# Two buffers for the bf16 copy of the routed rows, and the copies moved behind the normalisers' copy

### What does this kernel compute?

```python
h = modulate(rmsnorm(x, norm1_g), sh1, sc1)
u_a, v_a, q, k, v, gates = split(h @ w_in)
y_a = chunk_gmlp(gelu(u_a), gelu(v_a), ...)               # stage 1
y_b = window_gqa(rope_2d(q), rope_2d(k), v, k_ctx, v_ctx, sink)   # 16 heads, 128-token blocks,
                       # keys: 3 blocks + 256 context; p / (sum p + exp(sink - m))
g_a, g_b = split(sigmoid(gates + b_merge_gate))
x = x + g1 * ((g_a * (y_a @ w_proj_a) + g_b * (y_b @ w_proj_b)) @ w_out)
h2 = modulate(rmsnorm(x, norm2_g), sh2, sc2)
aff = softmax(h2 @ w_router)                              # end of stage 2
x = x + g2 * expert_choice_ffn(h2, ...)                   # stages 3 and 4: 512 rows for each of 16 experts
return rmsnorm(x, final_g)                                # stage 5
```

### What does the change do?

`h2b` gets two buffers, one for each tile of the block, placed in the space of `hTc` (the normalised context rows, which only the first steps of the stage read). The copies leave `pool_h2` for a function of their own, which runs at o = 2 and 3, where `pool_rden` of o = 1 is already done; the stores go from o = 2, 3 to o = 4, 5, behind three loads of the merge, and each buffer has its own semaphore. One VectorE semaphore of stage 3 is folded into another.

```diff
--- before.py
+++ after.py
@@ -681,7 +681,7 @@
         s_x1, s_sq, s_h2, s_hp, s_hb = (sem("x1_ready"), sem("x1_squared"), sem("h2_scaled"),
                                                sem("h2_ready"), sem("h2_bf16"))
         s_h2t, s_rmx, s_rx, s_lg = sem("h2T_ready"), sem("route_max"), sem("route_exp"), sem("aff_ready")
-        s_h2st, s_rb = sem("h2_stored"), sem("rden_broadcast")
+        s_h2st, s_rb = [sem("h2_%d_stored" % i) for i in range(2)], sem("rden_broadcast")
         s_acc, s_aff = [sem("acc%d_stored" % i) for i in range(2)], [sem("aff%d_stored" % i) for i in range(2)]
         with ExitStack() as ph:
             hTr = sb(ph, "hTr", [128, 3, 8, 256], BF16)
@@ -705,7 +705,6 @@
             xres = sb(ph, "xres", [128, 2, D])
             h2f = sb(ph, "h2f", [128, 2, D])
             junk = sb(ph, "junk", [128, D], BF16)
-            h2b = sb(ph, "h2b", [128, D], BF16)
             wr = sb(ph, "wr", [128, 8, NE])
             sink = sb(ph, "sink", [128, 16])
             nsink = sb(ph, "nsink", [128, 16])
@@ -720,6 +719,7 @@
             lg = sb(ph, "lg", [128, 2, NE])
             lg2 = sb(ph, "lg2", [128, 2, NE])
             h2T = g1_bc[:].rearrange("p (k c) -> p k c", k=8)
+            h2b = hTc[:].rearrange("p (j k) c -> p j (k c)", j=2)
 
             GEND = 32 * (NM + 2)
             OFF_P = {1: ("kv", 0), 4: ("q", 0), 6: ("q", 1), 8: ("KT", 0), 12: ("QT", 0)}
@@ -827,12 +827,12 @@
                     m, t = F - 1, g // 16 + 3
                     if o == 2 and 0 <= F - 3 < NM:
                         sp_aff(2 * (F - 3) + 1)
-                    if o in (2, 3) and 0 <= F - 2 < NM:
-                        i = 2 * (F - 2) + o - 2
-                        sp.wait_ge(s_hb, i + 1)
-                        sp.dma_start(out=h2_d[rows(i), :], in_=h2b[:]).then_inc(s_h2st, 16)
                     if o in (1, 2, 3) and 0 <= m < NM:
                         sp_ma(4 * m + o - 1)
+                    if o in (4, 5) and 0 <= F - 2 < NM:
+                        i = 2 * (F - 2) + o - 4
+                        sp.wait_ge(s_hb, i + 1)
+                        sp.dma_start(out=h2_d[rows(i), :], in_=h2b[:, i % 2, :]).then_inc(s_h2st[i % 2], 16)
                     if o == 8 and 0 <= m < NM:
                         sp_ma(4 * m + 3)
                     if o in (6, 7) and 0 <= m < NM:
@@ -1337,10 +1337,15 @@
                 i = 2 * m + j
                 pool.wait_ge(s_h2, i + 1)
                 pool.tensor_tensor(out=h2f[:, j, :], in0=h2f[:, j, :], in1=B2_bc[:], op=ALU.add).then_inc(s_hp, 1)
+
+            def pool_h2b(m, j):
+                i = 2 * m + j
                 pool.wait_ge(s_hp, i + 1)
-                if i >= 1:
-                    pool.wait_ge(s_h2st, 16 * i)
-                pool.tensor_copy(out=h2b[:], in_=h2f[:, j, :]).then_inc(s_hb, 1)
+                if i == 0:
+                    pool.wait_ge(s_pd, done2("kvc", 1))
+                if m >= 1:
+                    pool.wait_ge(s_h2st[j], 16 * m)
+                pool.tensor_copy(out=h2b[:, j, :], in_=h2f[:, j, :]).then_inc(s_hb, 1)
 
             def pool_wout(k):
                 pool.wait_ge(s_wol[k % 2], 16 * (k // 2 + 1))
@@ -1380,6 +1385,8 @@
                         pool_h2(F - 1, 0)
                     if 0 <= F - 2 < NM and o == 0:
                         pool_h2(F - 2, 1)
+                    if 0 <= F - 2 < NM and o in (2, 3):
+                        pool_h2b(F - 2, o - 2)
                 pool_cast_to(3 * NE)
 
             stage2_sp()
@@ -1388,7 +1395,7 @@
             stage2_dve()
             stage2_pool()
             end2 = [(s_pd, len(seq2)), (s_rx, 2 * NM), (s_lg, 4 * NM), (s_hb, 2 * NM), (s_sq, 2 * NM), (s_pvv, 4 * NT),
-                    (s_acc[0], 16 * NM), (s_acc[1], 16 * NM), (s_h2st, 32 * NM), (s_aff[0], 16 * NM), (s_aff[1], 16 * NM)]
+                    (s_acc[0], 16 * NM), (s_acc[1], 16 * NM), (s_h2st[0], 16 * NM), (s_h2st[1], 16 * NM), (s_aff[0], 16 * NM), (s_aff[1], 16 * NM)]
         mid.close()
         e4 = ExitStack()
         NS = 5
@@ -1459,7 +1466,7 @@
                 act_piece(P)
 
         s_c3 = sem("stage3_consts")
-        s_r3, s_tdve, s_cand = sem("routing_product_done"), sem("affT_dve"), sem("candidate_counted")
+        s_r3, s_cand = sem("routing_product_done"), sem("candidate_counted")
         R_AFF, R_CNT, R_NEED = 1, 2, 2 + NBIS
         R_CHOSEN, R_TOT, R_CS, R_EX = R_NEED + 1, R_NEED + 2, [R_NEED + k for k in (3, 5, 6, 7)], R_NEED + 4
         R_TILE, R_ROWS = R_NEED + 8, R_NEED + 9
@@ -1610,12 +1617,12 @@
                 V.inc(dve.memset(ones512[:], 1.0))
                 V.inc(dve.memset(prv[:, :, :, 0], 0.0))
                 dve.wait_ge(s_r3, R_AFF)
-                dve.tensor_copy(out=affT[:], in_=ps[0]).then_inc(s_tdve, 1)
+                V.inc(dve.tensor_copy(out=affT[:], in_=ps[0]))
                 dve.wait_ge(s_c3, 112)
                 V.inc(dve.tensor_copy(out=tri_b[:], in_=tri_f[:]))
                 V.inc(dve.tensor_scalar(out=ntri_b[:], in0=tri_f[:], scalar1=-1.0, scalar2=1.0, op0=ALU.mult, op1=ALU.add))
                 V.inc(dve.tensor_copy(out=trit_b[:], in_=trit_f[:]))
-                dve.wait_ge(s_tdve, 1)
+                dve.wait_ge(V.sem, V.n)
                 for it in range(NBIS):
                     dve_search(it)
                 dve_choose()
```

### What did one profiled run look like?

The page is one execution under the profiler, slowest core; times in us unless marked ns, Lnnn a source line. Parts: engine busy times, 40 slices in busy tenths (PEclk is TensorE's granted clock), DMA queues, the critical chain, the costliest instruction groups (busy, mean ns, idle before and its releaser), DMA issues.

```text
span 3800.4 us, 57978 instructions; the slowest of 8 cores (3757.8 to 3800.4 us)
## 1 busy us (share of the span) xinstructions
PE 3140.2 (83%) x18349; PEld 1756.3 (46%) x18673; DVE 1776.7 (47%) x3855; ACT 1479.0 (39%) x2873; POOL 664.8 (17%) x606
## 2 busy tenths in 40 slices
PE   7899997688787878787877627999999999999970
PEld 6444443355454555555555523444444444444430
DVE  2666654566565656565665452233332333323216
ACT  1323331565565656565656322222222222222203
POOL 2000001322222222222222202111211111111000
PEclk9999998899898999998999758999999999999995
DMA  9956756766645455454554383888888888888739
GB/s 234 193 131 150 148 125 140 127 96 113 114 95 112 99 118 110 97 115 94 113 107 100 83 267 100 252 259 258 258 264 264 257 253 255 246 263 255 232 82 335
DMA packets 229925, 656.69 MB, mean 173 GB/s; under 512 B 20704, under 2 KB 60416, under 8 KB 220416
## 3 DMA queue, kind: packets, MB, share of 16 engines
q1 hardware_dynamic: 151664, 468.43, 38.6%
q0 software_dynamic: 75664, 167.76, 27.4%
q10 hardware_dynamic: 2304, 16.78, 1.2%
HBM read 668.34 MB, written 202.11 MB: 229 GB/s over the span
## 4 chain that ended last, share of the span: by engine, by line
PE 70%; DVE 10%; issue 7%; DMA 6%; ACT 4%; POOL 1%; DVEq 0%; SPq 0%; ACTq 0%; POOLq 0%
PE psw L128 59%; PE psw L931 3%; PE psw L916 3%; DMA h_s<-s_h2b 2%; DVE psw L1181 2%; ACT s_PT L1035 1%; PE psw L908 1%; PE psw L939 1%; DMA s_wblk<-w_ada 1%; PE psw L909 1%; ACT s_Pb L1043 1%; PE psw L1759 1%; DMA ma_s<-s_mab 1%; DMA s_xin<-acc_s 1%; DVE s_tb L590 1%
## 5 line engine op out<-in xcount | busy, mean ns | idle before, releaser
L1181 DVE CUSTOM_DVE_ANT_0 psw<-psw,s_mask,s_nsink 128x640 f32<-128x640 f32 x512 | 454.9, 889 | 369.2 <-PE psw L909 367.0
L1043 ACT ACTIVATE s_Pb<-psw,s_nm 128x640 bf16<-128x640 f32 x512 | 407.2, 795 | 273.4 <-DVE s_nm L1181 250.7
L128 PE MATMUL psw<-s_xeT,s_wg 128*128 128x512 bf16 x2008 | 481.9, 380 | 5.6 <-issue 2.2
L1818 ACT ACTIVATE s_sg<-psw 128x512 f32<-128x512 f32 x256 | 152.7, 597 | 853.8 <-PE psw L128 843.4
L128 PE MATMUL psw<-s_xeT,s_wu 128*128 128x512 bf16 x2007 | 479.7, 379 | 2.2
L1849 DVE TENSOR_TENSOR s_hTm<-psw,s_sg 128x512 bf16<-128x512 f32 x256 | 177.0, 692 | 645.4 <-PE psw L128 638.3
L128 PE MATMUL psw<-s_wd,s_hTm 128*128 128x512 bf16 x1997 | 450.4, 379 | 20.9 <-DVE s_hTm L1849 18.2
L916 PE MATMUL psw<-s_ident_b,s_Pb 128*128 128x128 bf16 x2560 | 236.5, 225 | 96.5 <-ACT s_PT L1035 75.2
L128 PEld LDWEIGHTS psw<-s_xeT,s_wg 128*128 128x128 bf16 x2048 | 200.6, 98 | 246.0 <-issue 5.8
L128 PEld LDWEIGHTS psw<-s_xeT,s_wu 128*128 128x128 bf16 x2048 | 200.4, 98 | 241.8 <-issue 0.3
L128 PEld LDWEIGHTS psw<-s_wd,s_hTm 128*128 128x128 bf16 x2048 | 196.7, 98 | 249.5 <-issue 25.7
(11 more groups left out here) (221 smaller groups left out, 4644.5 us busy)
## 6 DMA issues: line engine op xcount, KB each, us to landing
s_stg<-w_exp_gate SPq DMA_DIRECT2D x128, 1024.0 KB, 8.4
wd_s<-w_exp_down POOLq DMA_DIRECT2D x32, 2048.0 KB, 19.6
s_stg<-w_exp_up SPq DMA_DIRECT2D x64, 1024.0 KB, 14.6
s_wd<-wd_s SPq DMA_DIRECT2D x32, 2048.0 KB
wu_s<-w_exp_up POOLq DMA_DIRECT2D x16, 2048.0 KB, 19.6
s_wu<-wu_s SPq DMA_DIRECT2D x16, 2048.0 KB, 17.1
s_wblk<-w_ada SPq DMA_DIRECT2D x10, 2048.0 KB, 22.9
s_xt<-x SPq DMA_DIRECT2D x32, 512.0 KB, 9.3
```

What stands on the lines that cost most here:

```text
L128: inst = pe.matmul(out, l, r, start=(i == 0), stop=(i == n - 1))
L1043: act.activation(out=Pb[:, n % 4, :], in_=psw[n % 2][:, 128:768], func=AF.Exp, scale=-1.0, bias=nm[:, P % 2, i:i + 1], accum_out=den[:, P ...
L1181: dve.tensor_tensor_reduce(out=S, in0=S, in1=mask[:, mi, :], scale=1.0, scalar=nsink[:, i:i + 1], op0=ALU.add, op1=ALU.min, accum_out=nm[: ...
L1818: act.activation(out=sg[fc % 2][:], in_=ps[bank(ex, 2 * fc)], func=AF.Silu).then_inc(s_silu2, 1)
```

### How fast was the old version?

| | before |
|---|---|
| time, median of 3 runs | 3819.39 us (3817.45 to 3826.74) |
| profiled execution: span of the slowest core | 3800.4 us (all cores 3757.8 to 3800.4) |
| PE busy | 3140.2 us, 83% |
| DVE / ACT / POOL busy | 47% / 39% / 17% |
| chain that ended last, by engine | PE 70%, DVE 10%, issue 7%, DMA 6%, ACT 4%, POOL 1% |
| the store of `h2b` in that chain | 2% of the span |
| granted TensorE clock, mean of that core | 0.926 |

### What happened to the run time?

Run time went down by 4.1%.

| | before | after |
|---|---|---|
| time, median | 3823.06 us (4 runs, 3817.45 to 3845.8) | 3670.2 us (4 runs: 3669.45, 3669.66, 3670.74 and 4061.12) |
| ratio | | 0.9594, 95% interval 0.9555 to 0.9634 |
| profiled execution, slowest core | 3800.4 us | 3669.5 us |
| profiled execution, median of the cores | 3783.8 us | 3658.5 us |

In some executions one half of the chip had a lower TensorE clock; they are left out of every comparison here, and where such an execution was profiled only the cores of the other half are read.

A forecast was written before the change was run, and what follows sets the result against it. The prediction took PE's in-order wait for GpSimd's normalisers' copy, held behind a store, as on the attention stage's path. It summed 3819 - 115 - 15 + 10 to about 3709, or 3694 with more restart gain, and said 3702 us, between 3675 and 3735.

The forecast's parts named there:

- The main cause: Attention stage: PE's transposes of the normalisers wait for GpSimd's copy, queued behind a bf16 copy awaiting the one buffer's store.
- The size of the wait: Attention stage: PE waited 142.8 us for the normalisers' copy; with 1.6 us left in 15 passages, about 115 us come off.
- the base: Whole kernel: 3819 us, the time before the change from which the forecast took its savings.
- The sum: Whole kernel: 3819 - 115 - 15 + 10, given as about 3709 us.
- the second half of the cheaper restart: Attention stage: the rest of the possible 30 us from faster matmuls after idles, taking 3709 to 3694 us if it comes.
- The 10 us to be given back: Attention stage: bf16 copies beside VectorE's rotary and mask work, and merge loads nearer the 2 MB weight transfers, cost 10 us.
- The restart term: Attention stage: transposes and matmuls behind them run faster after shorter waits, up to 2 us a passage; 15 us counted.
- The way to the other side: Attention stage: weight transfers delay merge and residual loads, PE waits there, copies slow VectorE; about 3825 us; same 0.02, slower 0.02.

### Why the forecast had the right direction and too small a gain

The forecast said: GpSimd's normalisers' copy stands behind a wait for a store; this takes about 115 us off PE's path, 15 us come back from cheaper restarts, 10 us are given back, and the time falls from 3819 to 3702 us. It fell to 3670.2, 153 us below the kernel before, where 117 were forecast.

**The main cause holds.** The kernel was slow because GpSimd, running its queue in order, waited for the store of the single bf16 buffer ahead of the copy that PE needed next. PE's wait for that copy fell from 137.2 to 31.1 us in the stage (medians of the cores). Giving a second buffer and leaving the order as it was brought 108 of the 153 us in the time of the kernel; moving the copies (and their stores) behind and keeping one buffer brought 120, with GpSimd still waiting 106 us for the store. Either alone brings most of the gain, and all of it takes both.

**The size of the wait was right.** On the core that the forecast read, 142.8 us became 27.8, so 115.0 came off, for 115 forecast (106.1 by the medians of the cores). The wait of GpSimd has a long and a short kind, by whether a 2 MB weight transfer is in flight: with those transfers kept away from the store it fell from 102.1 to 60.6 us (core 2) and the kernel by 42 us, and the longest of the idles of PE that were left, on each of the eight cores, lay where the transfers had not been kept away.

**The step that failed by the most is the base.** The forecast took what one profiled execution showed off the median of other executions. The profiled one was among the quick ones: its median core took 3783.8 us, while in five later ones the median core took 3794.9 to 3812.3. The slowest core, which is the metric, also lay 14 to 39 us behind the median core in these five, and 11 to 14 after the change. In the profiled executions the stage gave 131.4 us (medians of the cores); the other 22 of the 153 lie in this difference between executions. What the usual execution of the kernel before had more of, no trace here shows.

**The sum was added up wrongly.** 3819 - 115 - 15 + 10 is 3699 and not 3709, and with the second half of the cheaper restart 3684 and not 3694. The middle of the two, which the forecast took, would have been 3692 and not 3702: 10 us of the miss are this slip.

**The 10 us to be given back did not come.** On core 5 the wait and PE's busy time give 125.5 us and the stage shrank by 127.5, so no new cost ate into them. VectorE's busy time in the stage did not rise beside the moved copies (856.43 to 851.77 us). The merge's loads did get slower, as was feared (from issue to landing 10.1 us at the median instead of 6.0 on core 0), but GpSimd waited for them only once, 1.3 us. From the last of the normalisers' copies to the end the kernel took as long as before (medians of the cores 1668.9 and 1668.7 us), so the semaphore folded in stage 3 plays no part either.

**The restart term, 15 us "of the possible 30", was halved without a row behind it.** PE's busy time in the stage fell by 17 to 25 us for the same matmuls on the four cores where they can be compared (20.8 on core 5). Before, after 13.27 us of idle the four transposes took 1.09 us and the five next 0.74, and the value products behind them 1.79; after the change they took 0.63, 0.44 and 1.24 in a passage of the same kind. The granted clock was 0.50 of full speed, the lower of its two levels (1.2 GHz), in the 2 us of such a restart, and 1.00 (2.4 GHz) in the same place after the change. Of the 15 passages 14 or 15 restarted with slow transposes before and none after, on the three cores counted. The Trainium skill ("TensorE: Matmul & The Clock Gate", Part 1, What's actually happening) says that a hardware block sets the clock "based on how busy the PE has been recently". The traces agree: the clock fell while PE stood idle and rose again only when it had been at work for a while.

So 117 us forecast would have been 127 with the sum put right, the stage gave 131 in the profiled executions (the wait 106, the restarts and a few us of other idle 25, nothing given back), and the base makes it 153.

**The way to the other side was not taken.** The fear was that the weight transfers would hold up the merge's loads and PE would wait there instead. PE did wait behind late merges, 14.1 us in all on one core, but only with one buffer in the later place, where GpSimd's own wait for the store had made them late.

### What carries over to other kernels?

Look, in each engine's queue, at what stands behind a wait for a DMA: the wait costs what the next engine needs from behind it, not what it lasts. Moving the needed piece ahead and giving the buffer a twin each remove most of that; do both if even short idles remain, because TensorE's restart after an idle of 4.02 us was as slow as after 13.27. When an idle of TensorE goes, count the slow matmuls behind it too, take the base and the saving from the same execution, and add the terms up once more.

### What was not expected of the hardware?

Where the transposes restarted slowly, it did not matter how long the idle had been: with two buffers alone an idle of 4.02 us was followed by transposes of 1.09 and 0.74 us, with GpSimd's second copy repeated eight more times ahead of the normalisers' copy, one of 10.49 us by the same 1.09 and 0.74. The repeated copies, which added some 136 us of idle, therefore added only 4.6 us of PE busy time (1113.10 to 1117.66 on core 5).

Fast transposes after an idle do not mean that the restart was free: the lower clock can set in behind them. With two buffers alone, some idles of 2.48 us were followed by transposes that took over 0.9 us and others by transposes that took under 0.7, and so was one idle of 4.52 us in the kernel before (core 4). There the transposes still ran at 1.00, and the matmuls behind them at 0.50:

```profile
839.51 0.63 PE L939 MATMUL psw<-s_ident_f,s_rdb 128*128 128x128 f32 x4 [4.52 <-POOL s_rdb L1353]
839.98 0.59 PE L916 MATMUL psw<-s_ident_b,s_Pb 128*128 128x128 bf16 x5
```

```profile
839.50:840.00 0.50, 0.48 (x5) 0.49 (x6) 0.00 (x0) 0.00 (x0) 0.50 (x1) 1.00 0.97 176
840.50:843.50 3.00, 2.78 (x10) 1.27 (x10) 0.95 (x2) 2.08 (x4) 0.00 (x0) 0.50 1.09 212
```

VectorE also waited for GpSimd inside a single instruction. In the kernel before (GpSimd, then VectorE):

```profile
1386.87 2.35 POOL L1339 TENSOR_TENSOR s_h2f<-s_h2f,s_B_bc 128x1024 f32<-128x1024 f32 x1 [0.67 <-DVE s_h2f L1252]
...
1387.63 1.62 DVE L1192 TENSOR_TENSOR s_den<-s_den,s_es 128x8 f32<-128x8 f32 x1
```

The sum of 8 elements took 1.62 us and ended at 1389.25, as GpSimd's addition ended (1386.87 + 2.35 = 1389.22); after the change the same instruction, started after GpSimd's addition had ended, took 0.16 us. The Trainium skill ("SBUF — State Buffer", SBUF: two separate sides) calls the port pair that the two share an exclusive lock; this passage agrees with it.
